# Expert loop: where the gathers, turns and scatter products of a pair stand, and a second buffer for its outputs

**Profiler page.** How to read it: one execution, slowest core, us unless ns; L and a number is a source line. 1 busy time by engine, 2 the same in 40 slices (tenths; PEclk the granted TensorE clock), 3 DMA queues, 4 the chain that set the end, 5 groups by cost and what they waited for, 6 DMA issues and landing times.

```text
span 1190.9 us, 19876 instructions
## 1 busy us (share of the span) xinstructions
PE 1108.9 (93%) x6970; PEld 989.8 (83%) x6972; DVE 973.9 (82%) x1097; ACT 767.5 (64%) x827; POOL 0.2 (0%) x4
## 2 busy tenths in 40 slices
PE   5999999989999999989799999998999999999995
PEld 5999999888887777877689999998887787778784
DVE  6999966656889998889769997756559889898887
ACT  5534564555878888878644445445457877887875
POOL 0000000000000000000000000000000000000000
PEclk9999999999999999989899999999989999999988
DMA  8744544421899999988924354544238999988982
GB/s 320 264 136 155 177 168 172 157 89 56 320 368 339 349 340 346 349 316 330 360 75 168 127 189 156 177 142 163 86 142 314 342 352 359 343 337 337 343 338 108
DMA packets 40536, 289.01 MB, mean 243 GB/s; under 512 B 4496, under 2 KB 4752, under 8 KB 5648
## 3 DMA queue, kind: packets, MB, share of 16 engines
q1 hardware_dynamic: 40464, 288.09, 65.6%
HBM read 287.03 MB, written 1.05 MB: 242 GB/s over the span
## 4 chain that ended last, share of the span: by engine, by line
PE 66%; DVE 15%; issue 9%; ACT 6%; DMA 3%; DVEq 1%; SPq 0%; ACTq 0%
PE bank L347 10%; PE bank L349 9%; PE bank L348 9%; DVE wlo L899 9%; PE bank L574 6%; PE bank L575 6%; PE bank L555 5%; PE bank L520 5%; PE bank L512 3%; ACT whi L634 3%; DVE gates L1232 2%; DMA raw<-experts_in 2%; PE bank L587 1%; PE bank L588 1%; ACT L646 1%
## 5 line engine op out<-in xcount | busy, mean ns | idle before, releaser
L899 DVE TENSOR_TENSOR wlo<-raw,whi 128x2048 fp32r<-128x2048 f32 x268 | 607.2, 2288 | 111.0 <-ACT whi L634 109.0
L634 ACT ACTIVATE whi<-raw 128x2048 fp32r<-128x2048 f32 x268 | 509.7, 1913 | 129.2 <-DMA raw<-experts_in 45.2
L347 PE MATMUL bank<-a_hi,whi 128*128 128x256 f32 x960 | 277.1, 289 | 6.8 <-DVE a_lo L899 6.7
L349 PE MATMUL bank<-a_hi,wlo 128*128 128x256 f32 x960 | 271.6, 283 | 0.0
L348 PE MATMUL bank<-a_lo,whi 128*128 128x256 f32 x960 | 271.5, 283 | 0.0
L347 PEld LDWEIGHTS bank<-a_hi,whi 128*128 128x128 f32 x960 | 184.0, 192 | 11.0 <-DVE a_lo L899 9.6
L348 PEld LDWEIGHTS bank<-a_lo,whi 128*128 128x128 f32 x960 | 184.1, 192 | 1.2 <-issue 1.0
L349 PEld LDWEIGHTS bank<-a_hi,wlo 128*128 128x128 f32 x960 | 184.0, 192 | 0.0
L574 PE MATMUL bank<-whi,xg_odd 128*128 128x512 f32 x256 | 109.4, 427 | 7.6 <-DVE wlo L899 6.3
L574 PE MATMUL bank<-whi,b_hi 128*128 128x512 f32 x256 | 108.8, 425 | 6.1 <-DVE wlo L899 5.7
L575 PE MATMUL bank<-wlo,xg_odd 128*128 128x512 f32 x256 | 102.2, 399 | 0.0
(11 more groups left out here) (188 smaller groups left out, 1443.4 us busy)
## 6 DMA issues: line engine op xcount, KB each, us to landing
raw<-experts_in SPq DMA_DIRECT2D x192, 1024.0 KB, 5.7
raw<-dense_in SPq DMA_DIRECT2D x76, 1024.0 KB, 4.9
qk<-mem_in SPq DMA_DIRECT2D x3, 1024.0 KB, 9.5
xT<-x_in SPq DMA_DIRECT2D x1, 1024.0 KB, 5.0
out<-tmp SPq DMA_DIRECT2D x4, 256.0 KB, 2.2
const<-constants_in SPq DMA_DIRECT2D x1, 730.5 KB, 6.3
const<-constants_in SPq DMA_DIRECT2D x1, 512.0 KB, 17.0
vec<-vectors_in SPq DMA_DIRECT2D x1, 282.0 KB, 6.3
```

The lines of the kernel that those rows point to most:

```text
L347: mm(out, hi[:, w], src[0][:, x], start=k == 0, stop=False)
L349: m = mm(out, lo[:, w], src[0][:, x], start=False, stop=k == rows - 1)
L634: return activate(out, src, ACT.Copy)
L899: return ve.tensor_tensor(out, src, hi.bitcast(F32), ALU.subtract)
```

**Old kernel.**

| | before |
|---|---|
| median of 3 runs, us | 1200.82 (1200.27 to 1203.9) |
| the profiled execution: its time, its span, us | 1192.66, 1190.9 |
| TensorE, VectorE, ScalarE busy, us of the span | 1108.9, 973.9, 767.5 |
| mean granted clock of TensorE | 0.985 |
| HBM read, MB | 287.03 |
| `whi` and `wlo` of one 128x2048 chunk, mean ns | 1913, 2288 |
| one down product over 512 columns (L587), mean ns, count | 395, 256 |
| a load of 1 MB of experts, us from issue to landing | 5.7 |

**Task.**

```python
def _grouped_moe(h, w_router, b_router, w_gate, w_up, w_down):
    b, s, d = h.shape                       # 1, 256, 1024
    t = h.reshape(b * s, d)
    ...                                     # gates: two non-zero weights of 16 for each token
    y = jnp.zeros((b * s, d), jnp.float32)
    for e in range(N_EXPERTS):              # 16; D_EXPERT 512
        he = jax.nn.silu(t @ w_gate[e]) * (t @ w_up[e])
        y = y + gates[:, e:e + 1] * (he @ w_down[e]).astype(jnp.float32)
    return y.astype(h.dtype).reshape(b, s, d)
```

**Patch.** The four gathers, which stood behind chunks 2 (two of them), 4 and 6, stand behind chunks 0, 2, 3 and 6, in banks 1, 2, 3 and 1. The turn of the first expert and its silu move from chunk 5 to chunk 4, the transposes of the gates and the copy of them from chunk 4 to chunk 5. The eight scatter products, which stood behind chunks 3, 5 and 7, stand behind chunks 5, 8, 9, 10 and 11. For that `y_sum` has two buffers, one for each pair of a loop step. The waits that guard the banks follow.

```diff
--- before.py
+++ after.py
@@ -144,7 +144,7 @@
         r_rms = tmp[:, 1024:1024 + S]
         gated = gates[:, 0:256]
         gatedT = (gates[:, 256:512], gates[:, 512:768])
-        y_sum = gates[:, 768:1792]
+        y_sum = (sg, gates[:, 768:1792])
         y_part = gates[:, 1792:2816]
         gu = (gates[:, 3072:4096], v)
         silu = cz
@@ -160,7 +160,9 @@
         W = ps[0:4]
         ACC = ps[4:8]
         FIRST_GATHER_BANKS = (W[3], W[0], W[1], W[3])
-        GATHER_BANKS = (W[0], W[3], W[3], W[1])
+        GATHER_BANKS = (W[1], W[2], W[3], W[1])
+        GATHER_AFTER = {0: 0, 2: 1, 3: 2, 6: 3}
+        SCATTER_AFTER = {5: (0, 1), 8: (2, 3), 9: (4, 5), 10: (6,), 11: (7,)}
 
         ident = const[:, C_ID:C_ID + P]
         ones = const[:, C_ONE:C_ONE + P]
@@ -513,11 +515,11 @@
                                    onehot[:, b * P:(b + 1) * P], start=b == 0, stop=b == TB - 1)
                     m.then_inc(s["gathered"], 1)
 
-                def scatter(blocks, slots_T):
+                def scatter(blocks, of_step):
 
 
                     for f in blocks:
-                        m = mm(ACC[f // 2][:, (f % 2) * S:(f % 2 + 1) * S], y_sum[:, f * P:(f + 1) * P], slots_T,
+                        m = mm(ACC[f // 2][:, (f % 2) * S:(f % 2 + 1) * S], y_sum[of_step][:, f * P:(f + 1) * P], gatedT[of_step],
                                start=False, stop=False, skip_group_check=True)
                     return m
 
@@ -534,7 +536,7 @@
                     gather(i, FIRST_GATHER_BANKS[i])
 
 
-                nothing = y_sum.bitcast(BF16)
+                nothing = y_sum[1].bitcast(BF16)
                 for i in range(4):
                     mm(ACC[i][:], nothing[:, 0:P], nothing[:, 0:512], start=True, stop=False, skip_group_check=True)
 
@@ -545,7 +547,7 @@
                         t = pe.snap(it + pairs)
                         g = pe.snap(t + l)
                         pair_base = pe.snap(t * PAIR + (l + 1) * DENSE + RAW)
-                        mine, last_T = xg[of_step], gatedT[1 - of_step]
+                        mine, last = xg[of_step], 1 - of_step
 
                         def turn(x):
 
@@ -562,12 +564,12 @@
 
 
                                 x, up, c = q // 4, q % 4 // 2, q % 2
-                                if q in (0, 2, 4):
-
-                                    pe.wait_ge(s["y_ready"], g * 4 + q // 2 + 1)
-                                if q == 6:
-
-                                    pe.wait_ge(s["xg_ready"], g * 4 + 7)
+                                if q == 0:
+
+                                    pe.wait_ge(s["y_ready"], g * 4 + 1)
+                                if q in (2, 4, 6):
+
+                                    pe.wait_ge(s["xg_ready"], g * 4 + 4 + q // 2)
                                 out = W[2 * x + up]
                                 for k in range(4):
                                     tok = mine[:, x * D + (c * 4 + k) * P:x * D + (c * 4 + k + 1) * P]
@@ -587,40 +589,34 @@
                                         mm(W[2 * x + o][:], rows, hi[:, w], start=c == 0 and k == 0, stop=False)
                                         m = mm(W[2 * x + o][:], rows, lo[:, w], start=False, stop=c == 1 and k == 1)
                             m.then_inc(s["expert_used"], 1)
-                            if q == 2:
-
-                                pe.wait_ge(s["gate_copied"], t * 2 + 1)
-                                pe.wait_ge(s["onehot_ready"], pe.snap(g + l) + 2)
-                                gather(0, W[0])
-                                pe.wait_ge(s["y_ready"], g * 4 + 4)
-                                gather(1, W[3])
-                            if q == 3:
-                                scatter((0, 1, 2), last_T)
+                            if q in GATHER_AFTER:
+                                i = GATHER_AFTER[q]
+                                if i == 0:
+                                    pe.wait_ge(s["onehot_ready"], pe.snap(g + l) + 2)
+                                if i < 3:
+
+                                    pe.wait_ge(s["y_ready"], g * 4 + 2 + i)
+                                else:
+                                    pe.wait_ge(s["gatedT_ready"], t + 1)
+                                gather(i, GATHER_BANKS[i])
+                            if q in SCATTER_AFTER:
+                                scatter(SCATTER_AFTER[q], last)
                             if q == 4:
-
-                                pe.wait_ge(s["xg_ready"], g * 4 + 6)
-                                gather(2, W[3])
-                                pe.wait_ge(s["up_copied"], t * 2 + 1)
+                                turn(0)
+                            if q == 5:
+
                                 pe.wait_ge(s["gated_ready"], t + 1)
                                 for b in range(TB):
                                     m = nc.tensor.transpose(W[1][:, b * P:(b + 1) * P], gated[:, b * P:(b + 1) * P], ident)
                                 m.then_inc(s["gatedT_psum"], 1)
-                            if q == 5:
-
-                                turn(0)
-                                scatter((3, 4), last_T)
-                            if q == 6:
-                                pe.wait_ge(s["gatedT_ready"], t + 1)
-                                gather(3, W[1])
                             if q == 7:
-                                scatter((5, 6, 7), last_T)
                                 turn(1)
 
                 add_pairs(pe, pairs_done, n)
                 after = pe.snap(pairs_done)
                 pe.wait_ge(s["y_ready"], (after + l) * 4 + 4)
                 for i in range(4):
-                    scatter((2 * i, 2 * i + 1), gatedT[1]).then_inc(s["scattered"], 1)
+                    scatter((2 * i, 2 * i + 1), 1).then_inc(s["scattered"], 1)
                 norm_sum(W[2][:, 0:S], l * 3 + 3)
 
                 pe.wait_ge(s["xg_ready"], pe.snap((after + l + 1) * 4))
@@ -861,15 +857,15 @@
                                 for o in range(2):
                                     copy(y_part[rows, o * 512:(o + 1) * 512], W[2 * x + o][rows, :]).then_inc(s["y_part_ready"], 1)
                             round_chunk(q + AHEAD, pair_rounds)
-                            if q == 4:
-                                keep_gathered(2, g + 1, GATHER_BANKS[2], xg[1 - of_step])
+                            if q == 5:
                                 act.wait_ge(s["gatedT_psum"], t + 1)
                                 copy(gatedT[of_step], W[1][:, 0:S]).then_inc(s["gatedT_ready"], 1)
-                            if q in (5, 7):
+                            if q in (4, 7):
                                 x = q // 7
                                 act.wait_ge(s["turned"], t * 2 + x + 1)
                                 activate(silu[:, x * S:(x + 1) * S], W[2 * x][:, 0:S], ACT.Silu).then_inc(s["he_silu"], 1)
-                            for i in {2: (0, 1), 6: (3,)}.get(q, ()):
+                            if q in GATHER_AFTER:
+                                i = GATHER_AFTER[q]
                                 keep_gathered(i, g + 1, GATHER_BANKS[i], xg[1 - of_step])
                 add_pairs(act, pairs_done, n)
 
@@ -1104,7 +1100,7 @@
                             h = slice(i * 512, (i + 1) * 512)
                             rest_of_piece(l, H_O + i, a_lo[:, h], M[i][:], a_hi[:, h])
 
-                        ve.memset(y_sum, 0.0)
+                        ve.memset(y_sum[1], 0.0)
                         ve.memset(gatedT[1], 0.0).then_inc(s["zeroed"], 1)
 
                 def rest_of_tokens(n, i):
@@ -1229,7 +1225,7 @@
                                 for o in range(2):
                                     half = slice(o * 512, (o + 1) * 512)
                                     dve.wait_ge(s["y_part_ready"], t * 4 + 2 * x + o + 1)
-                                    ve.tensor_tensor(y_sum[rows, half], W[2 * x + o][rows, :], y_part[others, half], ALU.add
+                                    ve.tensor_tensor(y_sum[of_step][rows, half], W[2 * x + o][rows, :], y_part[others, half], ALU.add
                                                      ).then_inc(s["y_ready"], 1)
                             rest_of_chunk(q + AHEAD, pair_base)
```

**Predicted.** It took TensorE's 33.8 us as a pair's floor, with nothing saturated alone. A gain of 1.1 us less 0.2, for 16 pairs, made 14 us, rounded down to 12: from 1200.8 to 1189 us, range 1175 to 1202.

**Effect.** New time over old: 0.9876, so faster.

The changed kernel takes 1185.66 us (median of 4, 1183.11 to 1187.56) against 1200.55 us of the kernel before (4 executions). The ratio is 0.9876, 95% interval 0.9832 to 0.9920: 14.9 us less. Timed again it was 1187.63 against 1198.58 us, ratio 0.9894 (0.9856 to 0.9931).

A forecast was written before the change was run, and what follows sets the result against it.

The forecast's parts named there:

- The bound: Pair loop: nothing saturated alone; a pair can lose at most about 2.2 us before TensorE itself is the bound.
- the one wait that it books as gain: Pair loop: TensorE's transposes waited on VectorE's gate product, 5.4 us in five pairs, 1.1 us each; coming one chunk later removes it.
- Nothing in the loop is saturated: Pair loop: of 36.00 us TensorE is busy 33.74 to 33.87, VectorE 32.28 to 32.54, ScalarE 29.6; DMA engines 0.90 to 0.92.
- Two waits would go: Pair loop: transposes' wait for the gate product, 1.1 us each, and VectorE's SwiGLU wait on ScalarE, 1.0 us each, should go.
- 0.9 us for each pair: Pair loop: the transposes' 1.1 us gained, 0.2 given back to late weights; over 16 pairs 14 us less.
- Evening out the products: TensorE's wait for weights, 5.3 us in nine, should shorten in part as products are spread more evenly over the chunks.
- 0.2 us for weights arriving late: Each pair: part of the transposes' 1.1 us gain is given back, because loads are already at nine tenths.
- The forecast's rival: Pair's beginning: gather puts two more copies on ScalarE before the next rounding; 0.6 us for each pair, 1210 us; slower 0.09.
- A gather was put at 1.68 us: Behind chunk 2: two gathers stood together, each taken as 1.68 us of TensorE, 0.84 us for each half.

**Why the prediction was right, and where it was not.**

The kernel took 1185.7 us; forecast were 1189 with 1175 to 1202, and faster. The bound was read rightly. That the sum came out near is luck: the one wait that it books as gain brought 4 us when it was removed alone, and spreading the scatter products, without which nothing is gained, stood in no term.

- Nothing in the loop is saturated, and TensorE's busy time is the floor: right. TensorE was busy 33.7 us of the best new pairs, which take 34.7 to 34.8.
- Two waits would go (TensorE for the gates before the transposes, VectorE for the silu): right, neither is found after.
- 0.9 us for each pair, because the transposes' wait of 1.1 us goes: this is the step that failed. With the transposes moved alone, the kernel took 1196.2 us, 0.33% less instead of 1.2%. From 870 to 1160 us, 5.4 us of that wait went and 5.9 us came back at the gathers: the first gather's wait for ScalarE's copy of the gate half grew from 3.9 us in three pairs to 6.9 in five, and the last gather's wait for the copy of the transposed gates is new, 2.9 us in four. The wait for weights stayed.
- Evening out the products was given only a part in the waits for weights and no term of its own. It is the part without which nothing is gained: the changed kernel with the eight scatter products put back behind chunks 3, 5 and 7 took 1206.7 us, 0.41% more than before.
- Of new waits the sum held only 0.2 us for weights arriving late. No such wait is found; the wait for weights, 6.1 us in ten from 870 to 1160 us before, is gone. Two others came: the second turn waits 0.8 us in each pair for the copy of the up half, which the moved scatter products had covered, and chunk 2 waits about 0.9 us for the first gather's copy (6.2 us in 7).
- The forecast's rival had the right copies in another role: two more copies on ScalarE would hold up the rounding of the next chunk, 0.6 us a pair. It is the copy itself that comes late, behind the rounding of a chunk whose load is late; in one pair the load was 1.64 us late and TensorE lost 2.04. It costs, but less than is won.
- A gather was put at 1.68 us, 0.84 for each half. The row read there (0.84 us, x8) is a whole gather, which is eight products. No term of the sum used it.
- The granted clock stood in no term. Part of the gain is there: mean 0.9860 after, 0.9815 before, up to 5 us.

The main cause of the measured outcome is that two moves act together: the scatter products spread over the chunks 5 and 8 to 11, and the transposes one chunk later. Both together and nothing else gave 0.9914 (0.9879 to 0.9949) of the time before, the whole change 0.9876 and 0.9894. The scatter products spread alone gave 1.0039, the transposes moved alone 0.9967. With every execution moved to one granted clock, by 11 us for each 0.01, the two add up: 4.7 us less for the spread products, 2.0 for the moved transposes, 6.5 for both. The other part is the clock: 0.9815 before, 0.9730 with the products spread alone, 0.9843 with both.

Spreading takes away the wait for weights at the pair's start, where, as the order of the work suggests, TensorE had run ahead through four chunks without other work. With the gates' wait still there the granted clock fell below 1 in ten of fourteen pairs, and in seven pairs the transposes behind that wait were already slow (0.53 or 0.69 us instead of 0.44). With that wait gone too, the mean clock rose to 0.9843. The profiled execution of the kernel with the products spread alone also shows 7.5 us more idle time in fourteen pairs than before, so that its gain of 4.7 us at equal clock rests on the slope and not on this trace.

Three things stay open. With the gathers put back the kernel took 1190.4 us, 0.9941 (0.9910 to 0.9972), and at equal clock it is as fast as the changed kernel within 2 us; whether the gathers' places raise the clock (0.9802 against 0.9860, on two chips) isn't shown. The earlier first turn was not tried alone. And that the short waits make the clock fall is read from one trace and from the clock's return when one of them is removed; no run varied the waits by themselves.

**What to carry to other kernels.**

In a loop where TensorE, VectorE and the DMA engines are busy nine tenths and ScalarE eight, a wait is not a term that can be subtracted. Before a wait is booked as a gain, look at what the waiting engine meets next and whether that is ready earlier too; and before work is moved, look at which copy it was covering, because the product that leaves exposes it. Before a row that adds up waits is read as one wait, look at each in the timeline: here the row of the gathers held two kinds. Try the parts of such a change in pairs, not only one by one: here each one alone gave little or cost time, and the two together gave most of the gain. And put the mean granted clock beside every time: a difference of 0.4% in time can be one of a few short falls of the clock.

**What was unexpected of the hardware.**

TensorE's clock moved with the arrangement of the same instructions. The spread scatter products alone had a mean granted clock of 0.9730 over 11 executions, the kernel before 0.9815 over 53, the changed kernel 0.9860 over 11, all with the same products. A fall halves the pace for a few microseconds (products at 0.43 instead of 0.23 us), and the one examined came after three waits of 0.9 to 1.1 us. The length of a single wait doesn't tell it: a pair of the changed kernel with one wait of 2.04 us kept a granted clock of 1.00. In the Trainium skill (TensorE: Matmul & The Clock Gate, "HAM oscillation — how this bites in real kernels") a loop is described in which TensorE waits for a transfer in each pass, drops to half rate and pays for it in each; here it was ten of fourteen passes, with shorter waits.

Within one kernel the time followed the clock from execution to execution: a common slope fitted over 130 executions of all kernels gives 11 us for each 0.01 of mean granted clock (standard error 0.7), close to a hundredth of TensorE's 1108 us busy. It is a fit within kernels, and the kernel with the scatter products spread alone lies at clocks (0.967 to 0.978) mostly below those of the kernel before (0.975 to 0.989).
